# Modulation tiles summed on VectorE, a split gather, paired heads and two more weight slots in a two-block transformer kernel

**Profile.** How to read it: one execution, slowest core, us unless ns; L and a number is a source line. 1 busy time by engine, 2 the same in 40 slices (tenths; PEclk the granted TensorE clock), 3 DMA queues, 4 the chain that set the end, 5 groups by cost and what they waited for, 6 DMA issues and landing times. The chain is left out here.

```text
span 2634.0 us, 35391 instructions
## 1 busy us (share of the span) xinstructions
PE 2123.0 (81%) x15628; PEld 1235.5 (47%) x15628; DVE 633.3 (24%) x1157; ACT 343.0 (13%) x692; POOL 96.9 (4%) x116
## 2 busy tenths in 40 slices
PE   7999998555566665667988875579999999999999
PEld 2444664122123222233544432255596884666874
DVE  1122454001011010112312210046653110561000
ACT  2101311000010000011110100022252000131000
POOL 0001000000000000000111100000030000100000
PEclk9999999999999999999999999999899999999999
DMA  9643507999999999999999999963702673314450
GB/s 380 239 166 137 193 33 304 421 424 424 423 424 420 420 424 417 420 406 424 424 424 424 423 424 424 424 253 116 254 3 73 215 267 126 120 65 128 153 201 29
DMA packets 159050, 755.20 MB, mean 287 GB/s; under 512 B 12265, under 2 KB 75881, under 8 KB 102194
## 3 DMA queue, kind: packets, MB, share of 16 engines
q1 hardware_dynamic: 158898, 752.94, 71.8%
HBM read 751.85 MB, written 1.05 MB: 286 GB/s over the span
## 5 line engine op out<-in xcount | busy, mean ns | idle before, releaser
L1208 PE MATMUL psum<-ring,arena 128*32 128x320 f32 x4096 | 358.2, 466 | 282.2 <-DMA ring<-w_up_dram 141.2
L1208 PEld LDWEIGHTS psum<-ring,arena 128*32 128x32 f32 x4096 | 111.4, 110 | 440.7 <-DMA ring<-w_up_dram 173.0
L681 PE MATMUL psum<-arena,ring 128*128 128x256 f32 x1408 | 304.8, 379 | 0.0
L1272 PE MATMUL psum<-ring,arena 128*32 128x512 f32 x1344 | 211.5, 605 | 110.3 <-DMA ring<-w_down_dram 110.3
L681 PEld LDWEIGHTS psum<-arena,ring 128*128 128x128 f32 x1408 | 267.7, 190 | 37.1 <-issue 0.8
L581 PE MATMUL psum<-ring,arena 128*128 128x512 f32 x480 | 215.7, 611 | 7.8 <-ACT arena L2812 3.4
L1272 PEld LDWEIGHTS psum<-ring,arena 128*32 128x32 f32 x1344 | 47.7, 109 | 248.4 <-DMA ring<-w_down_dram 173.7
L2390 DVE TENSOR_TENSOR arena<-arena,psum 128x320 f32<-128x320 f32 (+1 forms) x32 | 16.7, 520 | 583.0 <-PE psum L1208 577.1
L581 PEld LDWEIGHTS psum<-ring,arena 128*128 128x128 f32 x480 | 93.5, 196 | 126.9 <-issue 124.0
L711 PE MATMUL psum<-ring,arena 128*128 128x512 f32 x288 | 125.7, 599 | 0.0
L1217 PE MATMUL psum<-ring,arena 128*32 128x64 f32 x2048 | 119.8, 291 | 0.0
(11 more groups left out here) (379 smaller groups left out, 2181.7 us busy)
## 6 DMA issues: line engine op xcount, KB each, us to landing
ring<-w_gate_dram SPq DMA_DIRECT2D x128, 1376.0 KB, 18.1
ring<-w_up_dram SPq DMA_DIRECT2D x128, 1376.0 KB, 18.2
ring<-w_down_dram SPq DMA_DIRECT2D x112, 1536.0 KB, 20.0
ring<-w_mod_dram SPq DMA_DIRECT2D x72, 1024.0 KB, 7.0
ring<-w_ffn_in_dram SPq DMA_DIRECT2D x88, 512.0 KB, 5.2
ring<-w_ffn_out_dram SPq DMA_DIRECT2D x14, 1536.0 KB, 8.7
ring<-w_in_dram SPq DMA_DIRECT2D x16, 1024.0 KB, 7.0
ring<-hyb_w_dram SPq DMA_DIRECT2D x10, 1024.0 KB, 16.7
```

The costliest lines, as they stand in the source:

```text
L681: ins = nc.tensor.matmul(b[:, i * 256:(i + 1) * 256], ws[k // 4][:, k % 4, u, i * P:(i + 1) * P], R(XT + k * 256, 256), start=(k == 0), st ...
L1208: ins = nc.tensor.matmul(banks[u][c][32 * j:32 * j + 32, 0:GMAIN], R(XST + k * HALF + e * CAP, CAP), w3[:, 64 * c:64 * c + 64, QGROUP * j: ...
L1272: ins = nc.tensor.matmul(ybanks[half][32 * c:32 * c + 32, :], stationary, w, start=((half, c) not in begun), stop=(unit >= 36), skip_group ...
```

**Starting point.**

| What | Before |
|---|---|
| median of three runs | 2638.65 us |
| profiled execution | 2635.78 us, span 2634.0 us |
| TensorE (PE) busy | 2123.0 us, 81% |
| VectorE (DVE) busy | 633.3 us, 24% |
| ScalarE (ACT) busy | 343.0 us, 13% |
| GpSimd (POOL) busy | 96.9 us, 4% |
| DMA | 755.20 MB, mean 287 GB/s |
| mean granted TensorE clock | 0.977 of full |

**Computes.**

```python
def first_block(x, c, ctx, c_ctx, ...):
    mod, mod_c = silu(c) @ w_mod + b_mod, silu(c_ctx) @ w_mod + b_mod
    sh1, sc1, gt1, sh2, sc2, gt2 = split(mod, 6)          # mod_c likewise
    h  = modulate(rms_norm(x, g_pre1), sh1, sc1)
    hc = modulate(rms_norm(ctx, g_pre1), sh1c, sc1c)
    qn, kn, vn, qh, zf, zb, ih, gh = split_cols(h @ w_in)  # 8 blocks of 512; hc likewise
    na_o = neighbourhood_attention(qn, kn, vn, kn_c, vn_c, na_rpb)   # 8 heads of 64
    o_hl = hgrn2_bidir(qh, zf, zb, ih, ...)               # 4 heads of 128, chunks of 32, two directions
    mix  = concat([na_o, hgrn2_readout(o_hl, gh)]) @ w_out
    x = x + gt1 * rms_norm(mix, g_post1)
    h2 = modulate(rms_norm(x, g_pre2), sh2, sc2)
    # 16 experts; each takes its 32 best tokens:
    # down(silu(xs @ w_gate) * (xs @ w_up)), hidden width 2752, added back by token
    return x + gt2 * rms_norm(ec_moe(h2, w_router, w_gate, w_up, w_down), g_post2)

def second_block(x, c, ctx, c_ctx, ...):                   # w_mod_2[0], w_mod_2[1]: one per layer
    # layer 0: hybrid mixer (gated delta rule + grouped attention, 8 heads of 64), then a gated FFN
    # layer 1: conformer convolution, then a gated FFN
    ...
```

**Modification.**

- All of parts 1 and 2 of `mod1` and of `mod2_0` are weighed on VectorE during the eight projection blocks, 2, 2, 6, 6, 4, 4, 4 and 4 tiles in each (`WEIGHED`). Part 1 of `mod2_1` moves from the second attention to the first FFN, beside part 2.
- Both attentions compute the scores of two heads at a time, with the matmuls of the two heads (rows 0 to 63 and 64 to 127) alternating. Dividing by the sums comes two steps later for the first half of the heads.
- In the HGRN stage the decay matmuls are reordered, and the two directions' matmuls of the recurrence alternate head by head.
- The gather of rows is split: first the four first experts' 128 columns, in two banks; the other 384 columns follow between the first expert's weight steps (`gather_later`).
- The first expert's first gate and up tiles (128 x 2752) go to free space in the arena rather than the ring, loaded while the output projection runs.

```diff
+        WEIGHED = (2, 2, 6, 6, 4, 4, 4, 4)
+        def weighed_beside(n):
+            first = sum(WEIGHED[0:n])
+            whole = [("mod1", 1, k) for k in range(KT)] + [("mod1", 2, k) for k in range(KT)]
+            whole += [("mod2_0", p, k) for p in (1, 2) for k in range(KT)]
+            return whole[first:first + WEIGHED[n]]
...
                 project("in1", c, ...)
-                if n < 4:
-                    for k in range(4 * (n % 2), 4 * (n % 2) + 4):
-                        modulation_part("mod1", 1 + n // 2, k, 7 - n // 2, "c1")
+                for part in weighed_beside(n):
+                    weighed_part(*part)
...
             def scores1(i):
                 t, h = divmod(i, NA_HEADS)
-                base = HEAD * (h % 2)
-                b = next_bank(("na", i))
...
-                nc.tensor.matmul(b[:, 0:256], qk(2, h // 2, t * P, P, base), ...)
-                ins = nc.tensor.matmul(b[:, 256:512], qk(0, h // 2, t * P, P, base), ...)
+                for m in range(2):
+                    nc.tensor.matmul(result(("na", i + m))[:, 0:256], qk(2, h // 2, t * P, P, HEAD * m), ...)
+                for m in range(2):
+                    ins = nc.tensor.matmul(result(("na", i + m))[:, 256:512], qk(0, h // 2, t * P, P, HEAD * m), ...)
...
             def between_heads(i):
-                modulation_part("mod2_0", i // KT, i % KT, 4 + i // KT)
+                if i % 2 == 0:
+                    modulation_part("mod2_0", 0, i // 2, 5)
...
-            scaled_T("x2", after_first=lambda: last_modulation(range(2)))
+            scaled_T("x2")
...
-            for k in range(KT):
-                b = next_bank(("xs", k))
...
-                    ins = nc.tensor.matmul(b, R(XN2 + t * D + k * P, P), R(SEL + t * HALF, HALF), ...)
+            for g in range(2):
+                b = next_bank(("xs", g))
...
+                for i in range(4):
+                    for t in range(TT):
+                        ins = nc.tensor.matmul(b[:, i * SOON:(i + 1) * SOON], R(XN2 + t * D + (4 * g + i) * P, P),
+                                               R(SEL + t * HALF, SOON), ...)
+            def gather_later(k):
+                b = next_bank(("xs later", k), 6 + k % 2)
...
+                    ins = nc.tensor.matmul(b[:, SOON:HALF], R(XN2 + t * D + k * P, P),
+                                           R(SEL + t * HALF + SOON, HALF - SOON), ...)
...
                     for u in range(2):
+                        if e == k == 0:
+                            pe.wait_ge(first_weights_loaded[u], 16)
+                            w = first_weights(u)
+                        else: ...
+                    if e == 0:
+                        gather_later(k)
...
-                        if j % 8 == 7:
-                            jt = j // 8
+                        for jt in {9: [0], 15: [1]}.get(j, []):
...
@@ sync: order of the transfers
-            for p in range(2):
-                mod_in("mod2_0", T["w_mod_2"][0], p)
+            mod_in("mod2_0", T["w_mod_2"][0], 0)
             for h in (0, 1):
                 for c in range(2):
                     half_in("out1", T["w_out"], c, h)
-            mod_in("mod2_0", T["w_mod_2"][0], 2)
+            s.wait_ge(bank_filled[bank_of(("out1", 0, 1))], nth(("out1", 0, 1)))
+            for u, name in enumerate(("w_gate", "w_up")):
+                load(first_weights(u), T[name][0, 0:P, :], first_weights_loaded[u])
...
-            for k in range(KT):
-                for p in range(2):
-                    mod_in("mod2_1", T["w_mod_2"][1], p, k, k + 1)
+            mod_in("mod2_1", T["w_mod_2"][1], 0)
```

More of the change, by code:

```diff
@@ L196, in program @@
         mod_scale_ready = semaphore("mod_scale_ready")
+        first_weights_loaded = [semaphore(f"first_weights_{u}_loaded") for u in range(2)]
         mod_weighed = semaphore("mod_weighed")
@@ L322, in program @@
         XST, SALL, SEL, ACC = 4096, 8192, 12288, 13312
+        SOON = 4 * CAP
         DTAIL, TSPREAD = 21504, 22528
@@ L649, in attention @@
                     if i < n_steps:
-                        scores(i)
+                        if i % 2 == 0:
+                            scores(i)
                         if between:
@@ L673, in ffn @@
                             if n == 0 and 1 <= f <= KT:
-                                weighed_part("mod2_1", 2, f - 1)
+                                for p in (1, 2):
+                                    weighed_part("mod2_1", p, f - 1)
                             ws = [slot(slot_of((f"ffn{n}", f, h)))[:, 0:2048].rearrange("p (k u n) -> p k u n", k=4,
@@ L780, in scores1 @@
                 t, h = divmod(i, NA_HEADS)
-                base = HEAD * (h % 2)
-                b = next_bank(("na", i))
[L783 to L789, removed]
+                for m in range(2):
+                    next_bank(("na", i + m))
+                    if nth(("na", i + m)) > 1:
+                        pe.wait_ge(bank_drained[bank_of(("na", i + m))], nth(("na", i + m)) - 1)
+                for m in range(2):
+                    nc.tensor.matmul(result(("na", i + m))[:, 0:256], qk(2, h // 2, t * P, P, HEAD * m),
+                                     qk(3, h // 2, 0, 256, HEAD * m), start=True, stop=True, skip_group_check=True)
+                for m in range(2):
+                    ins = nc.tensor.matmul(result(("na", i + m))[:, 256:512], qk(0, h // 2, t * P, P, HEAD * m),
+                                           qk(1, h // 2, 0, 256, HEAD * m), start=True, stop=True,
+                                           skip_group_check=True)
+                    ins.then_inc(bank_filled[bank_of(("na", i + m))], 1)
             def values1(i):
@@ L823, in KLt @@
                 return R(PL + D + (2 * d + t) * HALF, HALF)
+            rotating[0] = ROTATING
             for d in range(2):
-                if d == 1:
-                    heads_T("out1", [MIX[t][0] for t in range(TT)], "nao")
                 pe.wait_ge(log_forget_ready, tally.due(log_forget_ready, 4))
@@ L841, in _ @@
                         ins.then_inc(bank_filled[bank_of(("hgc", d, t))], 1)
+                for t in range(TT):
+                    for kind in ("pre32", "suf32"):
+                        b = next_bank(("hg", kind, d, t))
+                        if nth(("hg", kind, d, t)) > 1:
+                            pe.wait_ge(bank_drained[bank_of(("hg", kind, d, t))], nth(("hg", kind, d, t)) - 1)
+                        ins = nc.tensor.matmul(b, const(f"{kind}_{d}"), ZL(d, t), start=True, stop=True,
+                                               skip_group_check=True)
+                        ins.then_inc(bank_filled[bank_of(("hg", kind, d, t))], 1)
+                if d == 0:
+                    heads_T("out1", [MIX[t][0] for t in range(TT)], "nao")
             b = next_bank("decay")
@@ L864, in _ @@
                             ins.then_inc(bank_filled[bank_of(("hgs", d))], 1)
[L865 to L873, removed]
             for d in range(2):
@@ L912, in _ @@
             for i in range(8):
-                for d in range(2):
[L914 to L925, removed]
@@ L926, in _ @@
-                for d in range(2):
-                    t, j = divmod(i if d == 0 else 7 - i, 4)
+                for d in range(2 if i < 7 else 0):
+                    next_bank(("hgkv", i, d))
+                    if nth(("hgkv", i, d)) > 1:
+                        pe.wait_ge(bank_drained[bank_of(("hgkv", i, d))], nth(("hgkv", i, d)) - 1)
+                for h in range(HG_HEADS if i < 7 else 0):
+                    for d in range(2):
+                        t, j = divmod(i if d == 0 else 7 - i, 4)
+                        rows_ = slice(32 * j, 32 * j + 32)
+                        ins = nc.tensor.matmul(result(("hgkv", i, d))[:, h * P:(h + 1) * P],
+                                               KLt(d, t)[rows_, h * P:(h + 1) * P],
+                                               IH(t)[rows_, h * P:(h + 1) * P], start=True, stop=True,
+                                               skip_group_check=True)
+                        if h == 3:
+                            ins.then_inc(bank_filled[bank_of(("hgkv", i, d))], 1)
@@ L929, in _ @@
+                for d in range(2):
                     pe.wait_ge(bank_drained[bank_of(("hgkv", i - 1, d) if i else ("hgs", d))],
                                nth(("hgkv", i - 1, d) if i else ("hgs", d)))
-                    st = R(SBUF_STATE(d, i % 2), HALF)
-                    for h in range(HG_HEADS):
+                for h in range(HG_HEADS):
+                    for d in range(2):
+                        t, j = divmod(i if d == 0 else 7 - i, 4)
+                        st = R(SBUF_STATE(d, i % 2), HALF)
@@ L985, in _ @@
             pe.wait_ge(selection_ready, tally.due(selection_ready, 2))
-            for k in range(KT):
-                b = next_bank(("xs", k))
-                if nth(("xs", k)) > 1:
-                    pe.wait_ge(bank_drained[bank_of(("xs", k))], nth(("xs", k)) - 1)
```

(112 more changed lines are left out.)

74 lines of the change are left out of this document (45 added, 29 removed).

**Outcome.** Faster: a run takes 1.6% less time than it did.

The changed kernel took 2600.79 us (median of four runs, 2599.35 to 2602.11); the kernel before, with one more run beside them, took 2643.03 us (2635.41 to 2647.83). The ratio is 0.9843, with a 95% interval of 0.9814 to 0.9872. Its borders are starts of groups in the two timelines of TensorE, so each difference is of two start times. The profiled execution of the kernel before is one of its fastest, so the 34.3 us are less than the 42.2 us between the medians.

The account below looks back on a forecast made before the run. Weight transfers near 424 GB/s were taken to bound the experts, TensorE the stages before and after. Gains of 46 us before the experts end and about 9 behind, 55 less 5 for new waits, gave 2588 us, range 2566 to 2618.

Parts of the forecast that it names:

- new waits: Whole kernel: 5 us given back from the 55 us of counted gains, for waits the change might create.
- up to the end of the experts: Projections, first attention, gather, HGRN stage and preloaded weight slots together, less closing sums: counted as -46 us.
- behind them about 9: After the experts: about -9 us, from paired heads and the later normalisation in the second attention.
- The step that failed: the projections: Input projections: four modulation tiles take 3.64 us of TensorE; sixteen leave it there, -14.6 us.
- The waits that were feared: Projections: 32 tiles weighed on VectorE, 75 us ahead of bank-emptying copies; if all stalled TensorE, about 2660 us; little expected.
- two closing sums: Projections: about +2 us on TensorE, from four new closing sums of about 1 us each (+4) in all.
- Mis-sized: the second attention: Second attention: two heads' scores run together, 7 us counted with the later normalisation's removed stall; about -9 behind the experts.
- a removed stall: Second attention: the later normalisation removes a stall of about 3 us.
- The first attention gave 15.0 us: First attention: eight tiles at 1.06 us leave it (-8.5 us), and two heads' scores running together save 6 us.
- The gather gave 9.8: Before the experts: the gather took 15.67 us; a quarter ahead of the first expert leaves about 5, so -10.5 us.
- the arena slots: Experts: two preloaded weight slots, 6.6 us of transfer each, but the first ring slot frees some 5 us later: -2 us.
- alternating the two directions: HGRN recurrence: interleaving it gives -3 us, as it soon meets a busy VectorE.

**Why the prediction was right in its total and wrong in three of its terms.**

**The main cause.** The time fell from 2643.03 to 2600.79 us for two reasons, both in stages that TensorE bounds. First, the experts start earlier, at 426.11 instead of 440.35 us in the profiled executions, and as the rate of the weight transfers bounds them they keep that lead and end 16.7 us earlier. This comes from the first attention (55.93 to 40.90 us) and the gather (15.60 to 5.79 us), against a projection stage that got 9.8 us longer. Second, the second attention and the steps behind it are 18.5 us shorter. With the paired heads undone alone the kernel took 2618.44 us, and the attentions 7.95 and 4.85 us longer. The gather was not put back alone: its 9.8 us are the difference of two traces, and TensorE is busy through it in both.

**The total.** The forecast was 2588 us with a range of 2566 to 2618; 2600.79 lies inside. The forecast came from 55 us of gains less 5 for new waits. The profiled executions show 34.3 us, the medians 42.2. That the total came this near is partly luck, as two misses offset each other: up to the end of the experts 46 us were counted and 16.7 came, behind them about 9 were counted and 17.6 came. The gain is 1.6%, and its interval excludes no change; by a threshold of 2% it would count as the same, to which a chance of 0.05 was given, though the forecast itself lay at 1.9%.

**The step that failed: the projections.** Taking sixteen tiles off TensorE there was counted as 14.6 us off the path. The work did leave, but the stage ended 9.8 us later (252.45 against 242.62 us). The waits that were feared were VectorE's additions in front of the copies that empty the banks; that kind showed little, as expected, and what came instead was the transfers' order. With six tiles between two blocks and six ring slots, the next block's weights went out only when the block had ended, and TensorE waited 10.73 and 6.78 us. These 17.5 us are most of the 22.4 us between the counted -12.6 (with two closing sums) and the measured +9.8. Of the feared kind were 5.56 us in which TensorE waited for the gate terms that VectorE computes behind four weighed tiles, against 1.79 us before the change. Spread with at most four tiles ahead of any block's weights and two beside each of the first two, the stage ended at 232.23 us, 10.4 us earlier than before the change: near the counted saving of about 12.6, with a wait of 5.96 us for the gate terms still in it. VectorE weighed the same 32 tiles in that run, the last three of them behind the stage's end. In the changed kernel it was itself idle for 12.40 us during the first of the two waits, until the sixth tile arrived, so the bare amount of its work does not explain them. Four tiles beside every block gave 241.82 us, because two other waits, 2.37 and 5.00 us, appeared where VectorE came late to its first tiles; so its pace matters at the start of the stage.

The Trainium skill's page "DMA: Bandwidth & Descriptors", in "Anatomy of one DMA — SWDGE (gpsimd) path", says that DMA engines do not wait on semaphores, and that any such wait is made by the issuing sequencer before dispatch. The trace agrees for the transfers that SyncE issues here: the issues of six tiles are spread over 34.66 us, and the weights behind them go out after the last, at 94.90 us, though VectorE had freed their slots by 73.3 us.

**Mis-sized: the second attention.** It was counted with the pairing and a removed stall, about 9 us in all; it gave 15.3, and 3.2 more up to the delta rule. Undone alone, the pairing is worth 4.85 us there (7 counted) and the later division 2.1 (3 counted). The rest, some 8 us if the parts simply add up, went with the weighed tiles beside its heads: their closing sum on TensorE alone took 1.87 us, and VectorE's busy time there fell from 42.34 to 23.92 us. TensorE in the kernel before:

```profile
1875.56 1.97 PE L1377 MATMUL psum<-arena 128*128 128x64 f32 x8 [3.05 <-DVE arena L1910]
1877.46 2.07 PE L1364 MATMUL psum<-arena 64*128 64x512 f32 x2
...
1894.97 2.83 PE L1377 MATMUL psum<-arena 128*128 128x64 f32 x16 [1.53 <-DVE arena L1910]
1897.72 1.94 PE L495 MATMUL psum<-ring,consts 128*32 128x512 f32 x8
```

Twice it waits for a copy that VectorE makes behind a weighed tile of 2.35 us, 3.05 and 1.53 us. Behind the first wait the granted clock was 0.57 from 1875 to 1883 us, and the eight matmuls of 1.97 us take 1.00 us elsewhere in the stage; this slow stretch cost about 3.2 us more, by the rows. Behind the second wait the clock was 0.50 up to the delta rule: that stretch took 9.03 us, and 5.82 us at full clock in the changed kernel, which has neither wait (7.83 and 7.16 us at 0.58 and 0.76 in two other kernels with the same code there). So the step had the stall right, but left out the slow clock behind it, the second wait and the closing sum. The weighed tiles were not put back alone, so this split rests on the two traces.

**Steps that held.** The first attention gave 15.0 us (14.5 counted): the pairing is 7.95 of it, measured alone, and eight tiles of 1.06 us are 8.5, together a little more than was gained; the later division is worth 2.6 us in the changed kernel, but the kernel before hardly had that stall. The page "TensorEngine Tiling (Array Packing)" of the Trainium skill, under "Key Properties", says that tiles of the array work in parallel; here the scores' matmuls of two heads on different 64 rows take 1.06 us together, where one head alone took 1.06. The gather gave 9.8 (10.5 counted) and the arena slots 2.5 in the traces and 2.2 when taken out alone (2 counted), since they delay the ring's first free slot by 4.5 us out of 6.6. Taking the last eight tiles out of the router stage gave nothing, as argued, and even cost 2.1 us, with the granted clock in that stage at 0.67 instead of 1.00.

**A step that gave nothing: the recurrence.** Three microseconds were counted for alternating the two directions. The matmuls did get shorter (the 16 of a step from 1.71 to 1.16 us and from 1.53 to 1.07), but TensorE then waits 0.74 us for VectorE's state in nearly every step, and longer at the end:

```profile
350.12 1.16 PE L949 MATMUL psum<-arena 32*128 32x128 f32 x16
352.01 1.07 PE L965 MATMUL psum<-arena 128*32 128x128 f32 x16 [0.74 <-DVE arena L2124]
...
363.59 1.92 PE L965 MATMUL psum<-arena 128*32 128x128 f32 x16 [1.83 <-DVE arena L2124]
```

The stage takes 23.12 us against 23.01. In the kernel before, the steps' matmuls followed each other without a wait; now VectorE's chain bounds them.

**What to carry to other kernels.**

When loads go through a ring in one order, count the items between a consumer's last load and its next: if as many stand there as the ring has slots, the next load goes out only when the consumer has finished, however idle the transfers are. (Here a block had two slots of six, and six tiles stood between; by the same count five would already do it, which no run tried.) Moving work to an idle engine moves the moment at which its buffers come free, so look at what queues behind those buffers, not only at the engine's load. Pair matmuls that use half the rows wherever two independent ones exist, and check which engine is next in the chain.

**What was not expected of the hardware.**

Work that only fills waits can keep TensorE's clock up. In the router stage the tiles between the steps were free before, and the granted clock stayed at 1.00 through the stage (401.98 to 424.75 us); without them its mean was 0.67 (395.44 to 420.32 us). The stretch from 400 to 420 us in both kernels (length, then busy time of TensorE, of its weight loads, of VectorE, ScalarE and GpSimd, then the granted clock, the DMA share and GB/s), first before, then after:

```profile
400.00:420.00 20.00, 17.12 (x135) 9.84 (x134) 12.11 (x39) 9.28 (x22) 0.00 (x0) 1.00 0.78 294
```

```profile
400.00:420.00 20.00, 8.31 (x52) 7.60 (x52) 11.41 (x36) 4.67 (x10) 0.00 (x0) 0.60 1.01 427
```

The granted clock's mean falls to 0.60 of 2.4 GHz, so most of the stretch runs at the lower level of 1.2 GHz, after TensorE had waited 3.79 us for the diagonals. The same sixteen matmuls that follow took 2.05 us before and 3.45 us after, and the stage grew by 2.1 us. In all six kernels without these tiles the same matmuls stand behind a wait of 3.79 us and take 2.96 to 3.78 us. No run put the tiles back alone, so the cause is read from the traces.
